# Three transformer blocks on one core: buffer addresses, the order of row sums, one weight transfer, and weight sums on another engine

**Profile.** The page is one execution under the profiler, slowest core; times in us unless marked ns, Lnnn a source line. Parts: engine busy times, 40 slices in busy tenths (PEclk is TensorE's granted clock), DMA queues, the critical chain, the costliest instruction groups (busy, mean ns, idle before and its releaser), DMA issues. The chain is left out here.

```text
span 4480.3 us, 45649 instructions
## 1 busy us (share of the span) xinstructions
PE 3883.6 (87%) x18042; PEld 3180.2 (71%) x18042; DVE 2216.1 (49%) x2292; ACT 1512.6 (34%) x1934; POOL 905.6 (20%) x793
## 2 busy tenths in 40 slices
PE   9965999999789987767899999789943979999996
PEld 8953788788577776655688877667733957887884
DVE  3776644432253556365655542344858446444222
ACT  2503434321222234244433331244144554343111
POOL 1110222222122210200222222111120512222221
PEclk9987999999899998878999999899966989999998
DMA  3310133422033322442122231122271541333221
GB/s 129 103 43 24 52 113 113 143 87 90 28 119 114 107 83 55 112 159 66 43 85 85 72 133 62 58 80 80 85 184 38 153 135 52 113 113 135 88 85 50
DMA packets 415979, 411.01 MB, mean 92 GB/s; under 512 B 102581, under 2 KB 359093, under 8 KB 415769
## 3 DMA queue, kind: packets, MB, share of 16 engines
q1 hardware_dynamic: 406408, 373.91, 26.5%
q10 hardware_dynamic: 9360, 34.21, 1.9%
HBM read 290.31 MB, written 117.75 MB: 91 GB/s over the span
## 5 line engine op out<-in xcount | busy, mean ns | idle before, releaser
L1130 DVE TENSOR_TENSOR h<-h,c_acc 128x1024 f32<-128x1024 f32 x120 | 146.4, 1220 | 533.8 <-PE c_acc L226 533.8
L195 POOL TENSOR_TENSOR w_wlo<-w_raw,w_whi 128x1024 fp32r<-128x1024 f32 (+2 forms) x90 | 214.1, 2379 | 934.8 <-ACT w_whi L189 934.8
L195 POOL TENSOR_TENSOR c_wlo<-c_raw,c_whi 128x1024 fp32r<-128x1024 f32 (+3 forms) x113 | 227.2, 2010 | 867.1 <-ACT c_whi L189 867.1
L224 PE MATMUL c_acc<-c_hi,c_whi 128*128 128x512 f32 x848 | 343.0, 404 | 19.8 <-POOL c_wlo L195 18.6
L224 PE MATMUL c_acc<-pair,c_whi 128*128 128x512 f32 x672 | 270.9, 403 | 90.3 <-POOL c_wlo L195 47.9
L225 PE MATMUL c_acc<-c_lo,c_whi 128*128 128x512 f32 x848 | 338.2, 399 | 0.0
L226 PE MATMUL c_acc<-c_hi,c_wlo 128*128 128x512 f32 x848 | 337.7, 398 | 0.0
L189 ACT ACTIVATE c_whi<-c_raw 128x1024 fp32r<-128x1024 f32 (+3 forms) x113 | 100.0, 885 | 676.0 <-PE c_acc L226 579.7
L224 PE MATMUL c_acc<-c_hi,w_whi 128*128 128x512 f32 x768 | 311.6, 406 | 19.1 <-POOL w_wlo L195 18.5
L224 PE MATMUL c_acc<-pair,w_whi 128*128 128x512 f32 (+2 forms) x768 | 281.6, 367 | 51.2 <-DVE h L1130 30.6
L225 PE MATMUL c_acc<-c_lo,w_whi 128*128 128x512 f32 x768 | 305.9, 398 | 0.0
(11 more groups left out here) (727 smaller groups left out, 9052.5 us busy)
## 6 DMA issues: line engine op xcount, KB each, us to landing
act<-ff_rest SPq DMA_DIRECT2D x86, 512.0 KB, 2.6
proj<-c_tot ACTq DMA_DIRECT2D x49, 512.0 KB, 2.6
w_raw<-in_w_in SPq DMA_DIRECT2D x48, 512.0 KB, 4.3
ff_low_u<-act SPq DMA_DIRECT2D x44, 512.0 KB, 5.9
ff_low_x<-act SPq DMA_DIRECT2D x42, 512.0 KB, 6.5
h<-proj SPq DMA_DIRECT2D x25, 512.0 KB, 5.9
c_raw<-in_w_in SPq DMA_DIRECT2D x25, 512.0 KB, 4.0
w_raw<-in_w_mlp_down SPq DMA_DIRECT2D x24, 512.0 KB, 3.9
```

Source lines behind the costliest of these rows:

```text
L195: pool.tensor_tensor(s.wlo[b][:, 0:kt, :], raw[:, 0:kt, :], s.whi[b][:, 0:kt, :].bitcast(F32), ALU.subtract).then_inc(s.lo[b], 1)
L224: pe.matmul(out, s.whi[b][:, k, :], x_hi, start=(k == 0), stop=False)
L1130: tt(hh, hh, flat(s.psum[:, 4 * b:4 * b + 4, :], T), ALU.add).then_inc(s.free[b], 1)
```

**Timings so far.**

| what | before |
|---|---|
| median of 3 runs | 4480.24 us (4478.24 to 4484.94) |
| the profiled execution | 4482.05 us, span 4480.3 us |
| TensorE clock granted, mean | 0.93 |
| PE busy | 3883.6 us (87%) |
| DVE busy | 2216.1 us (49%) |
| ACT busy | 1512.6 us (34%) |
| POOL busy | 905.6 us (20%) |

**Computes.**

```python
    x = x + jnp.einsum("bsc,cd->bsd", mix, w_out[l])
    h = rms_norm(x, norm_ffn[l])
    ff = jnp.square(jax.nn.relu(jnp.einsum("bsd,df->bsf", h, w_ff1[l])))
    x = x + jnp.einsum("bsf,fd->bsd", ff, w_ff2[l])
    return rms_norm(x, norm_final)
```

**Modification.**

1. Addresses: in the back halves the buffers `hi`, `lo` are put ahead of `tot`, rows are 1024 wide in place of 1040, and the one-column `low` becomes 128 columns, so that buffers start at multiples of the same size.
2. Row sums: in the last down group ScalarE takes the squares of tile t in turn t, not in turn t + 2.
3. The first down group's weights (all 8 output tiles, 1 MB) come in one transfer, issued during the last up step; before, two tiles came then and the others one by one.
4. The four sums and differences of weight halves of an up step move from GpSimd to VectorE, each set just ahead of the splits that use it.
5. In the first up step the matmuls that sum the squares over the partitions come one half product later.

```diff
-        c.tot = []
-        for b in range(2):
-            c.tot.append(sb(f"tot{b}", [P, T1]))
-            c.tot1_at = nc.sbuf_base - 4 * T1
-        c.inv = sb("inv", [P, T1])
+        T = SEQ if u else T1
         if u:
             c.hi, c.lo = sb("hi", [P, KD, SEQ], F32R), sb("lo", [P, KD, SEQ], F32R)
             c.hi_at = nc.sbuf_base - 8 * KD * SEQ
-        c.low = sb("low", [P, 1])
+        c.tot = [sb(f"tot{b}", [P, T]) for b in range(2)]
+        c.tot0_at = nc.sbuf_base - 8 * T
+        c.tot1_at = c.tot0_at + 4 * T
+        c.inv = sb("inv", [P, T])
+        c.low = sb("low", [P, P if u else 1])
...
+        down0_f = nc.alloc_sbuf_tensor_at(f"{name}_down0", [P, sizes[0], KD, P], F32, offset=c.tot1_at)
...
-        first_raw = [raw[1][:, :, 0:P], raw[1][:, :, P:2 * P]]
-        down_raw = lambda q: first_raw[q] if q < 2 else None
+        down_raw = lambda q: down0_f[:, :, q, :] if q < KD else None
...
-                            for q in range(2):
-                                sp.dma_start(first_raw[q][:, 0:sizes[0], :], down[:, 0:sizes[0], q * P:q * P + P])\
-                                    .then_inc(s.landed[q], 16)
+                            sp.dma_start(down0_f[:, :, :, :].rearrange("p k q c -> p k (q c)"), down[:, 0:sizes[0], :])\
+                                .then_inc(s["down0"], 16)
...
-                        if q >= 2:
+                        if q >= KD:
                             load_tile(sp, s, q % 2, outs + q // 2, down[:, f0:f0 + kt, t * P:t * P + P], kt)
...
-                        if final and t >= 2:
-                            tail_scalar(act, s, g, end, t - 2)
+                        if final and t < KD - 2:
+                            tail_scalar(act, s, g, end, t)
...
             def _(pool):
-                def sums(n):
...
-                for n in range(M):
-                    sums(n)
                 pool.wait_ge(s["product"], NP * (M - 1) + 4)
+                pool.wait_ge(s["down0"], 16)
+                for b in range(2):
+                    pool.sem_inc(s.landed[b], 16 * (KD // 2))
...
-                        if n == 0 and p == 1:
+                        if n == 0 and p == 2:
                             pe.wait_ge(s["m_tot_a"], KD - 1)
...
+                def sums(n):
+                    b = buf(n)
+                    first_in, second_in = (raw[b][:, 0::2, 0:P], raw[b][:, 1::2, 0:P])
+                    first_out, second_out = (raw[b][:, 0::2, P:2 * P], raw[b][:, 1::2, P:2 * P])
+                    s1, s2, s3 = es[b][:, 0, :, :], es[b][:, 1, :, :], e3[b][:, :, :]
+                    dve.wait_ge(s[f"w_in{b}"], 16 * (n // 2 + 1))
+                    if n == 1:
+                        dve.wait_ge(s.done[1], outs + 1)
+                    tt(s1, first_out, second_out, ALU.add).then_inc(s["w_sum"], 1)
+                    tt(s3, first_in, first_out, ALU.subtract).then_inc(s["w_sum"], 1)
+                    dve.wait_ge(s["w_sum"], 4 * n + 1)
+                    tt(s2, s1, first_in, ALU.subtract).then_inc(s["w_sum"], 1)
+                    dve.wait_ge(s["w_sum"], 4 * n + 3)
+                    tt(first_out, second_in, s2, ALU.subtract).then_inc(s["w_sum"], 1)
...
                 residual(6)
+                sums(0)
                 early01(3)
...
                 split(0, 3)
+                sums(1)
                 split(1, 0)
...
                     if n < M - 1:
+                        sums(n + 1)
                         split(n + 1, 0)
```

More of the change, by code:

```diff
@@ L150 @@
           "u_lo56",
-          "w_in0", "w_in1", "w_sum", "w_hi", "w_lo", "product", "copied", "added", "scaled0", "scaled1", "act0", "act1",
+          "w_in0", "w_in1", "down0", "w_sum", "w_hi", "w_lo", "product", "copied", "added", "scaled0", "scaled1", "act0", "act1",
           "put0", "put10", "put11", "x_in0", "x_in1", "x_in2", "x_in3", "x_hi", "x_lo")
@@ L559, in back @@
         e3_lo = [c.wlo[1][:, 0:QK, :], place("e31r", [P, QK, P], F32R, es1_at + 2 * QK * P * 4)]
-        hi_a, hi_s, hi_b, hi_3 = (c.whi[0], two(c.wlo[0]), place("hi_b", [P, KD, P], F32R, c.at + 6 * TILE_BYTES),
+        hi_a, hi_s, hi_b, hi_3 = (c.whi[0], two(c.wlo[0]), place("hi_b", [P, KD, P], F32R, c.tot0_at),
                                   c.wlo[1][:, QK:KD, :])
```

**Outcome.** Faster: a run takes 3.4% less time than it did.

| what | before | after |
|---|---|---|
| median | 4479.64 us (4478.24 to 4484.94, 4 runs) | 4325.97 us (4324.02 to 4331.55, 4 runs) |
| ratio | | 0.9657, 95% interval 0.964 to 0.9674 |
| span of the profiled execution | 4480.3 us | 4322.8 us |
| TensorE clock granted, mean | 0.93 | 0.94 |

The kernel became 154 us faster; 120 us were forecast, with 4330 us as the lower end of the range. The way was right and the size too small.

What follows compares the result with a forecast made beforehand. TensorE was taken to bound the three back halves, with the change acting where it stands idle. Terms: 94 + 28 + 7 - 9 = 120 us, giving 4360 us, range 4330 to 4400 us; faster 0.94.

Steps and rivals of the forecast that it cites:

- The main cause: Last down groups: squares behind their own tile remove all 11 TensorE waits on the late residual, 11 x 8.5 = 94 us.
- The step that failed: Later row-sum matmul and operands at congruent addresses in the back halves: together they give back some 7 us.
- the full pace: Back halves: TensorE at full speed holds 46 matmuls per 10 us, so a step of 84 matmuls takes 18 us.
- The first down group: Loading one transfer ahead removes 10 us lost per group, 28 us in three blocks, if VectorE keeps up.
- The sums on VectorE: Up steps: four sums, 2.7 us a step, hidden except in each block's first two steps, costing 9 us.
- The strongest way to the other side: Sums delay the weight splits behind them on VectorE every step: 54 x 2.7 = 146 us, ending at 4506 us; slower 0.03.

**Why the gain was larger than forecast.**

**The main cause was forecast and is shown.** The prediction said that in the last down groups ScalarE's squares came two tiles late, that VectorE therefore added the residual late, and that TensorE waited for the accumulator buffer 11 times, at about 8.5 us each with the slow clock behind a wait: 94 us. With this part alone put into the kernel before, the time fell by 100.7 us (4482.34 to 4381.66 us), two thirds of the measured gain. In the traces of the full change the three groups fell by 97.5 us, from 315.1 to 217.6 us, and their granted clock rose from 0.87, 0.82 and 0.91 to 1.00. All waits of this kind but one of 1.0 us went.

**The step that failed: 7 us for the congruent operands together with the later row-sum matmul.** Congruent means at the same place modulo 512 bytes. The prediction gave these addresses no mechanism and no row of the trace, only a share of 7 us. They change the pace of TensorE. Each matmul of 512 columns whose moving operand lies in `hi` or `lo` fell from 0.233 to 0.227 us, in a group of 384 from 89.6 to 87.0 us, at clock 1.00 and with no wait in either. With these two buffers alone put back to their old distance from the weights, 192 bytes past a multiple of 512, the changed kernel took 4368.48 us, 42.5 us more. This term alone carried the time out of the range: the other misses, 7 us too little for the row sums, 12 us too much for the transfer and 9 us lost that were not, came nearly to nothing together, which is luck.

The trace of before had it. Two neighbouring groups of the last block, of 384 matmuls each, neither with a wait, both at clock 1.00, took 87.09 us on the `pair`, the buffer at the far end of the memory, and 89.59 us on `hi` and `lo`. I read the full pace, 46 matmuls in 10 us, from a stretch on the pair and used it for all. That count also takes in matmuls cut by the ends of the stretch: the whole groups give 44 in 10 us on the pair and 43 on `hi` and `lo`, and a step of 84 matmuls takes 19.0 us after the change, not 18.

**The first down group: 28 us forecast, about 16 us measured.** The wait was read rightly: with the separate transfers put back into the changed kernel the first two groups of the three blocks took 16.2 us more, and the third product's wait in the last block's first group was 6.5 us in place of 1.9 us. The loss was also sized about rightly: with separate transfers these groups took 26.1 us more than at full pace. What failed is that one transfer would take all of it away: 9.9 us stay. In two of the blocks a wait of 1.9 us remains, and in the last block the granted clock is still 0.90 and 0.89 in the first 16 us of the group.

**The sums on VectorE: 9 us lost forecast, nothing found.** With the four sums per step back on GpSimd, all else changed, the kernel took 4323.71 us against 4325.97 us, with the ratios inside each other's intervals. In a full step the sums are hidden on either engine: 840 matmuls fit into 190 us in both. The strongest way to the other side, 146 us of sums in front of the splits, does not happen, because VectorE still idles in each step: it is busy 116 of 190 us. In the first two steps of a block, where the 9 us were expected, the waits moved from one operand to another: the row sums' three waits fell from 9.2 us in all to 0.5, and the wait on the weight splits rose from 3.4 to 12.7 us. With the sums back on GpSimd these two are 0.5 and 13.5 us, so the sums did not cause it; the later row-sum matmul may have, and was not tried alone.

**The sum.** 100.7 us for the row sums, 42.5 for the distance of the operands and 16 for the transfer make 159 us; 154 us were measured. The 5 us between them are not explained: the runs of one kernel differ by as much (the changed kernel's from 4324.02 to 4331.55 us). The second block's mixer took 5 us longer after the change, but between 451 and 456 us in the other runs as well; what sets it there was not tried.

**What to carry to other kernels.**

Compare the pace of a matmul between stretches that never wait and run at the same clock: if equal shapes differ there, look at the addresses of their operands, and try weights and moving operand at the same place modulo 512 bytes. That was worth 42.5 us here, in matmuls of 512 float32 columns with a weight load for each; other shapes and types were not tried. On an engine that works its list in order, an operation that waits for work two tiles behind also holds all that stands after it: put what frees a buffer ahead of it, or have its input made in the same turn. Work moved from one idle engine to another is worth only what ends a wait; here it was nothing.

**What the runs showed of the hardware.**

**The distance between the two operands of a matmul changes its pace.** Fully in step (distance a multiple of 512 bytes) 384 matmuls of 512 columns took 87.04 us; 128 or 192 bytes off 89.59 and 89.60 us; 320 bytes off, with the pair, 87.91 us. The place itself does not count: 96 past a multiple of 512 was slow with the weights at 416 and fast with the weights at 96. What the two reads share inside the chip was not measured, nor whether 256 bytes would do, nor why 320 bytes, seen on the pair alone, cost less than 192. The Trainium skill, "SBUF — State Buffer", section "SBUF: two separate sides", says that TensorE never waits on anyone at its ports and that weight loads have a read port of their own. By that one would expect no effect of the distance; these runs show 2.9%, with the address of the moving operand as the only change, and the measurement decides.

**VectorE behind GpSimd.** The sum of squares (two inputs, 1024 columns) takes 1.22 us when GpSimd idles, as near the end of the kernel before. Earlier in the last block's last group it took 2.52 us before and 2.33 us after, and both times it ended about 1.1 us after a split on GpSimd had ended (here, after, GpSimd from 4229.74 to 4232.14 us and VectorE's sum to 4233.22 us).

```profile
4429.30 1.22 DVE L366 TENSOR_TENSOR c_tot<-c_tot,ff_es 128x1024 f32<-128x1024 f32 x1 [1.12 <-ACT ff_es L341]
...
4229.74 2.40 POOL L195 TENSOR_TENSOR c_wlo<-c_raw,c_whi 128x1024 fp32r<-128x1024 f32 x1 [8.48 <-ACT c_whi L189]
```

The same section of the Trainium skill says that a VectorE operation with two inputs in SBUF and a GpSimd operation that reads SBUF exclude each other for a whole instruction; the trace agrees. After the change it holds up no residual, since that now stands ahead of the sum.
